# Spreading the second tile's recurrence between the first tile's merge pieces, in a block with two token mixers on eight cores

### What is the reference?

```python
def reference(x, c, ...):
    c_act = jax.nn.silu(c)
    mod = c_act @ w_ada[l] + b_ada[l]                       # (B, 3D)
    shift, scale, gate = jnp.split(mod, 3, axis=-1)
    h = _rmsnorm(x, g_norm[l]) * (1.0 + scale[:, None, :]) + shift[:, None, :]
    z = h @ w_in[l]                                         # (B, S, 8704)
    sc_b, sc_c, sc_v, sc_g, rg_v, rg_g, m_a, m_b = jnp.split(z, split_idx, axis=-1)
    # mixer A: gated short convolution
    u = _causal_dwconv(sc_c * sc_v, sc_conv_w[l], sc_conv_b[l])
    y_a = (sc_b * u * jax.nn.silu(sc_g)) @ sc_w_out[l]
    # mixer B: causal conv4 -> RG-LRU (block-diagonal gates, linear scan), times silu(gate)
    v = _causal_dwconv(rg_v, rg_conv_w[l], rg_conv_b[l])
    y_rg = _rg_lru(v, rg_w_a[l], rg_b_a[l], rg_w_x[l], rg_b_x[l], rg_lambda[l])
    y_b = (y_rg * jax.nn.silu(rg_g)) @ rg_w_out[l]
    g_a = jax.nn.sigmoid(m_a + b_merge[l, 0])
    g_b = jax.nn.sigmoid(m_b + b_merge[l, 1])
    merged = g_a * y_a + g_b * y_b
    x = x + gate[:, None, :] * (merged @ w_out[l])
    return _rmsnorm(x, g_final)
```

### What does the change do?

Tile 1 shares only the merge pieces 4 to 7 with tile 0; its items z0 to z3 and y0 to y3 read reloaded pieces of their own and come last. Tile 1's recurrence (r, g) is spread between tile 0's merge items, the gates G come one or two items later after their R, and the two V items (the rows of the adaLN gate) move from OPEN into PAIR. Tile 1's output projection stands wholly in FOURTH, but for its first item. At the start, the load of tile 1's x moves from ScalarE's queue to SyncE's, behind the first three blocks of tile 0's x and ahead of the fourth; the first cast waits until the third block of x has landed; the saves of the A pieces 0 to 2 wait for tile 1's use of the piece; the loads of the output weights are placed earlier, and tile 3's transposing DMA waits for an item of tile 2. The orders of the other engines follow. `V_POOL` is empty, so the new GpSimd form of `v_first` is never called.

```diff
 NSLOT = 5
 MERGED_1 = 3
 PA_1 = 4
+JOINT_FROM = 4
+WOUT_AT = (("A", 0, 7), ("M", 0, 2))
+LATE_SAVES = 3
+V_POOL = ()
 UB_POOL = (0, 1, 2)
 PA_POOL = (0, 1, 2)
...
 ORDERS = {
     "ACT": (
-        "1324xxxxxxxxhhhhhhhhhcgcgcgcgvrsvrwscwgcgvrstiewvrstiecwffqgcgvrstievwrstiecffwqgcgvrstiewvrstiecfwfgqcgvrstiewvrstfewif"
...
+        "xxx324xxxxxhhhhhhhhhcgcgcgcgvrsvrwscwgcgtievrfsvwrscwtiegfqctigefvrsvrwscwtiegfqctigefvrsvrwscwtiegfqctigefvrsvrwscwtieg"
...
     "SP": (
-        "cxxxxsssssxsssssrssrrsrsksrxxxsxsxxxssssbgtrxoxrxoxoxrorrrxxrotrxxxrorrrrrrrrrxoxorrrrrrrrrrrxxrrxtxrrxroxroxroxrorrrrrr"
...
+        "xxxc1xsssssxsssrsssrsrsssxxrsrsssskxxxsbgxxtrrrxxoorrxxxororrrrxxxrroxrrrrtrrrrrxrxoorxorrrrrrrrrrxxrrxtxrrxroxroxroxror"
...
-OPEN = ("A0 B0 a0 b0 A1 B1 a1 b1 R0 R1 A2 B2 a2 b2 R2 G0 R3 G1 A3 B3 a3 b3 R4 G2 R5 G3 A4 B4 a4 b4 R6 G4 R7 G5 A5 B5 a5 b5 "
-        "R8 G6 R9 G7 V0 r0 G8 r1 G9 A6 B6 a6 b6 V1 r2 g0 r3 g1 A7 B7 r4 g2 r5 g3")
-PAIR = ("Z0 r6 g4 Y0 r7 g5 Z1 r8 g6 Y1 r9 Z2 g7 Y2 g8 a7 b7 g9 z0 Z3 y0 Y3 z1 y1 Z4 Y4 P0@2 P1@2 z2 y2 Z5 Y5 z3 y3 Z6 Y6 "
-        "P2@2 P3@2 z4 y4 Z7 T0@2 Y7 T1@2 L0 L1 z5 T2@2 y5 T3@2 O0 O1 L2 L3 R0@2 O2 R1@2 O3 z6 y6 G0@2 z7 y7")
-THIRD = ("R2 A0 B0 P0 R3 G1 L0@1 O0@1 R4 A1 B1 G2 P1 R5 L1@1 O1@1 A2 B2 G3 R6 P2 A3 B3 G4 R7 P3 A4 B4 G5 R8 A5 B5 T0 G6 R9 A6 T1 B6 G7 "
+OPEN = ("A0 B0 a0 b0 A1 B1 a1 b1 R0 R1 A2 B2 a2 b2 G0 R2 R3 A3 G1 B3 a3 G2 b3 R4 R5 A4 G3 B4 a4 G4 b4 R6 R7 A5 G5 B5 a5 G6 b5 "
+        "R8 R9 A6 G7 B6 a6 G8 b6 r0 G9 r1 A7 B7 r2 ")
+PAIR = ("r3 g0 Z0 g1 Y0 r4 Z1 g2 Y1 r5 g3 a7 b7 Z2 r6 g4 Y2 Z3 r7 g5 Y3 r8 g6 Z4 Y4 r9 g7 V0 Z5 g8 Y5 V1 g9 P0@2 P1@2 Z6 Y6 z4 "
+        "y4 P2@2 P3@2 z5 Z7 y5 T0@2 Y7 T1@2 L0 L1 z6 T2@2 y6 T3@2 z7 y7 O0 O1 L2 L3 z0 y0 R0@2 O2 R1@2 O3 z1 y1 G0@2 z2 y2 z3 "
+        "y3 ")
+THIRD = ("R2 A0 B0 P0 R3 G1 L0@1 O0@1 R4 A1 B1 G2 P1 R5 A2 B2 G3 R6 P2 A3 B3 G4 R7 P3 A4 B4 G5 R8 A5 B5 T0 G6 R9 A6 T1 B6 G7 "
          "A7 T2 G8 B7 T3 G9")
-FOURTH = ("R0 L2@1 L3@1 R1 O2@1 Z0 O3@1 R2 Y0 Z1 G0 R3 Y1 G1 R4 Z2 G2 Y2 R5 Z3 G3 R6 Y3 G4 Z4 R7 G5 Y4 R8 Z5 G6 Y5 R9 Z6 G7 P0 P1 Y6 "
+FOURTH = ("R0 L1@1 R1 O1@1 L2@1 Z0 L3@1 O2@1 R2 Y0 Z1 O3@1 G0 R3 Y1 G1 R4 Z2 G2 Y2 R5 Z3 G3 R6 Y3 G4 Z4 R7 G5 Y4 R8 Z5 G6 Y5 R9 Z6 G7 P0 P1 Y6 "
           "G8 Z7 P2 G9 P3 Y7")
...
         return ("A", 0 if i == 1 else i, j)
     if k in "ZY":
-        return ("M", 0 if i == 1 else i, j)
+        return ("M", 0 if i == 1 and j >= JOINT_FROM else i, j)
...
         def fits(k, key):
             if k >= NSLOT:
                 return key in LEND[k]
-            return k != MERGED_1 or key[0] != "M" or key[1] > 0
+            return k != MERGED_1 or key[0] != "M" or key[1] > 1 or (key[1] == 0 and key[2] < JOINT_FROM)
...
-            if it == ("Y", 1, 0):
+            if it == ("Y", 1, JOINT_FROM):
                 assert MERGED_1 in free
                 free.remove(MERGED_1)
...
-                if key in (("M", 0, 4), ("M", 0, 6)):
-                    put("POOL", "w", "wout", (key[2] - 4) // 2)
+                if key in WOUT_AT:
+                    put("POOL", "w", "wout", WOUT_AT.index(key))
...
+    def all_of(kind, i):
+        return 1 + max(n for it, n in n_of.items() if it[:2] == (kind, i))
+
...
-        def load_x1():
-
-            for s in range(4):
-                e.dma_start(out=x1f[:, s * D:s * D + D], in_=x_d[TT + s * 128:TT + s * 128 + 128, :]).then_inc(sems[f"d_x1_{s}"], 16)
...
+            if m == 0:
+                w.wait_ge(*x_sem(("P", 0, 2)))
...
+            if key[0] == "A" and key[2] < LATE_SAVES:
+                w.wait_ge("zb", count_of("B", 1, key[2]))
...
         def turn(i):
-            w.wait_ge("mb", count_of("Z", i - 2, 7))
+            w.wait_ge("mb", all_of("Z", i - 2))
+            if i == 3:
+                w.wait_ge("zb", count_of("B", 2, 4))
...
+        def load_x1():
+
+            for s in range(4):
+                e.dma_start(out=x1f[:, s * D:s * D + D], in_=x_d[TT + s * 128:TT + s * 128 + 128, :]).then_inc(sems[f"d_x1_{s}"], 16)
```

More of the change, by code:

```diff
@@ L82 @@
     "ACT": (
-        "1324xxxxxxxxhhhhhhhhhcgcgcgcgvrsvrwscwgcgvrstiewvrstiecwffqgcgvrstievwrstiecffwqgcgvrstiewvrstiecfwfgqcgvrstiewvrstfewif"
-        "vsrqtisvrticgeeffcwwqgvrstiewvftserfiqcwgvrstievwfstreifaqbvtrsiewfwvtresfiqwabtsevrfivrswxawbtiexftqeifcgtieafbqxabxaba"
-        "babababababababhhhhhhhhovroswvrsowxabotixaebfvrscwgvrstiewfqosvrcxgxwtivresfcwohhhhghhhhtisvrcgeftiqsvrwcgewftivresfcqgw"
-        "tievrsfcwgtiecfqtigeiftsevfrqsvrabwowvrsowabtievrfswtievrfsqabtiwefvrsawbtievrfsqwtiaebfvrstiewfqvrsawbtiexfxvrsawbtiefq"
@@ L87 @@
[L87 to L90, removed]
@@ L91 @@
-        "wbvrsawbtievrsfwtievrfsqabtiwefvrsawbtievrsfqwtiaebfvrstiewfqvrsabtiwefvrsawbtiefqtiabiteeffqcgucgucougcougcougcougcugcu"
-        "gababababababababoooo"
+        "xxx324xxxxxhhhhhhhhhcgcgcgcgvrsvrwscwgcgtievrfsvwrscwtiegfqctigefvrsvrwscwtiegfqctigefvrsvrwscwtiegfqctigefvrsvrwscwtieg"
+        "fqctigefvrstievrfsqcwwgvrsvwrstieafbtiwefqvrsabtiwefvrstiecfwqgabvrstiewfabvrstiewfqvrstieabwfxxvrstiewfaqtbeiftiefaqbab"
+        "xxabababhhhahbhhhhoaobvrswvrsowxabotieaxbxfabvrscwgvrstiewfqvsrcogwtixvrsecfwgtievrfsqcwgtievrsfcwgtievrsfqcwghtivreshcf"
@@ new lines @@
+        "hwhghhtiehfcqhtigeitfesfvrqsvrabwvroswowabtievrfsowtievrfsqabtiwefvrsawbtievrsfqwtiaebfvrstiewfqvrsabtiwexfxvrsawbtiefqt"
+        "iabixtxeceffguqcughhhhhhhhcogucogucougcougcugcugvrsvrwsawbvrsawbtievrsfwtievrfsqabtiwefvrsawbtievrsfqwtiabefvrstiewfqvrs"
+        "abtixwexfvrsawbtiefqtiabixtxeecffugqcughhhhhhhhocgucogucogucougcugcugvrsvrwsawbvrsawbtievrsfwtievrfsqabtiwefvrsawbtievrs"
+        "fqwtiabefvrstiewfqvrsabtiwexfxvrsabtweifqtiabitxeefcfxugqcughhhhhhhohcgucugocogucogucugcugvrsvrwsawbvrsawbtievrsfwtievrf"
@@ L93 @@
+        "sqabtiwefvrsawbtievrsfqwtiabefvrstiewfqvrsabtiwexfxvrsabtweifqtiabixtxeceffugqcughhhhhhhhcogucogucougcougcugcugvrsvrwsaw"
+        "bvrsawbtievrsfwtievrfsqabtiwefvrsawbtievrsfqwtiabefvrstiewfqvrsabtiwefvrsawbtiefqtiabiteeffqcgucugcougcougcougcougcugcug"
+        "ababababababababoooo"
     ),
     "DVE": (
-        "01425xnxnxnxdxnxnhxnxnndhhhdhhdhpgupbgubpgubpgubvsvsccpgubpgubvsicvsicpumbzgpomgzuobvsicvsipcumbzgpomgzuobvsicvsipcugbmm"
-        "zpozugbovsicvsGcisvmmzzosvpgiouibpccmmzguGbvsoczisoHvimmpczguvbscozsivoimmzzoyvsYcciovsimmczzosyYovivcscxnyiYxnmmzzopigi"
@@ L97 @@
[L97 to L104, removed]
@@ L105 @@
-        "NllONOONN"
+        "01xnxn4x2n5dxnxxhnxnxndnhhhdhhdhpgupbgubpgubpgubvsvsccpgubpgubivscvspciugbmmzpozugboivsvcscpiugbmmzpozugboivsvsccpiugbmm"
+        "zpozugboivsvcscpiugbmmzpozugboivsivsmmpczcugbvszcsooviiycYmmzvsozcyoiYvsipcumbgzmozvsyociYvsyciYmmzvsozicyoYxxvsGcnnimmz"
+        "yoYzGioiHmmzzooyYyxYnxnyYyYyYyYttttONOyNYvsttcvsttOcxnNyOYNixnyxYnyYvscpgubvstictmmzzsvpgcOuibxNsvpncgubivsmmpzzguibvspc"
+        "cgubivsmmpzczguibvspcugbipmuzbmgziistvmmzsztttvcvOsyNYcOcNittvsyYOciNvsmmzyozYciovscivsyYmczmoizovsycYimmzvsozycoiYxxnvs"
@@ new lines @@
+        "ncyiYmmzzooyiixYnxnpgubmmpzuzgbt0otoaTapOgNutbtaTpOgNutbtaTpOuNgbttaTpOuNgbapugbap1ugbavsvsccyYvscivsyYcivsmmzyozYciovsc"
+        "ivsyYmczmoizovsycYimmzvsozyxocnYixvsnciyYmmzzooiyixYnxnpugbmmzpzuogbttoaaTOpNgutbtaTpOgNutbtaTpOgNutbtaTpOuNgbapugbapugb"
+        "avsvsccyYvscivsyYcivsmmzyozYciovscivsyYmczmoizovsycYimmzvsozycoiYxxnvsncyiYmmzzooyiiYxnpxungbmpzumgbtzotoaaTOtNpgtupbTgu"
+        "ObtNtaaTpOgNutbtaTpOgNubpaugbapugbavsvsccyYvscivsyYcivsmmzyozYciovscivsyYmczmoizovsycYimmzvsozycoiYxxnvsncyiYmmzzooyiixY"
@@ L106 @@
+        "nxnpugbmmpzuzgbtotoaaTpOgNutbtaTpOgNutbtaTpOuNgbttaTpOuNgbapugbapugbavsvsccyYvscivsyYcivsmmzyozYciovscivsyYmczmoizovsycY"
+        "immzvsozycoiYvsciyYmmzzooiyiYmmpzzgupbougbotataTpOuNgbtatTpOuNgbtatTpOuNgbtatTpOugbNapugbapugbayYyYyYyYyYyYyYyYttttttOtt"
+        "NOllNOONN"
     ),
     "POOL": (
-        "wwww1wwrhrxxxxwxxxxwwwwwukhhuakaukhhaukwasrswrukhhaukwasrwsrukhhzaukzsarwwsrukhhzaukzsarsrukhhazukzwasrswrwsrzzsrukhhauk"
-        "zsarwzsrukzhshrazsrzzsrwmsrzzmswwrsrxmxzzukhazzxxwmmwwmmwmmwmmmmmllllosrlolsrlloxomxmsrukhasrllzyzyorxuxskshallrukohasru"
@@ L110 @@
-        "khayzsrukzyhasrukhayzyzsrukhaukhyzayzsrlyzlylolzrssromsrmsrzzmsrsrmzzsrmszzmxxsmzzxmxkhzkzhrrkohkohkohkohkkhhsrsrmsrsrms"
-        "rzzmsrsrmzzsrmszrzxmxsrmzzxmxkhzkzhokhkohkohkohkhkhsrsrmsrsrmsrzzmsrsrmzzsrmszrzmxxsrmzzxmkxhkzhzokhkohkohkohkhkhsrsrmsr"
-        "srmsrzzmsrsrmzzsrmszrzmxxsrmzzxmxkhzkzhokhkohkohkohkhkhsrsrmsrsrmsrzzmsrsrmzzsrmszzmsmzzmkzzhkhkohkohkohkohkkmmmmmmmmlll"
+        "1rhrxxwwwwxwwwxxxxxwwwwwukhhuakaukhhaukasrswrukhwahukasrswrukhwhazukzwwasrsrukhhazukzasrswwrukhhazukzasrsrukhhazukzasrws"
@@ new lines @@
+        "wrukzhhsarwzsrmszrzmswwrukhazszrwmsrwwmszrzmxxwsrwzmzzzmxmxmmmmlllloomsrllsrllxoomxxmmsrukhasrllzyzysruokhaxsrukhasruyzz"
+        "ykhasrukhasruyzkyzhasrukhaukhyzayzlsryzylzllrsosrmollsrmosrzzmsrsrmzzsrmszzmxxsmzzxmxkhkzhzrrkohkohkohkohkkhhsrsrmsrsrms"
+        "rzzmsrsrmzzsrmszrzxmxsrmzzxmxkhzkzhokhkohkohkohkhkhsrsrmsrsrmsrzzmsrsrmzzsrmszrzmxxsrmzzmxkxhkzhzokhkhokohkohkhkhsrsrmsr"
```

(62 more changed lines are left out.)

### What does the profiler show before the change?

How to read it: one execution, slowest core, us unless ns; L and a number is a source line. 1 busy time by engine, 2 the same in 40 slices (tenths; PEclk the granted TensorE clock), 3 DMA queues, 4 the chain that set the end, 5 groups by cost and what they waited for, 6 DMA issues and landing times.

```text
span 1461.2 us, 23468 instructions; the slowest of 8 cores (1452.8 to 1461.2 us)
## 1 busy us (share of the span) xinstructions
PE 1382.6 (95%) x6416; PEld 630.5 (43%) x6544; DVE 997.6 (68%) x1477; ACT 862.7 (59%) x1290; POOL 393.4 (27%) x615
## 2 busy tenths in 40 slices
PE   0799999999999999999999999999999999999996
PEld 0444444434444444444444444444444444444442
DVE  1458999831578997877587766877577775777514
ACT  2327689821557778862688437874488635873211
POOL 2233433332435662211122101221022211221013
PEclk9999999999999999999999999999999999999999
DMA  9999994968658346566445664376445774435611
GB/s 201 183 181 213 217 220 129 211 141 181 197 186 239 140 146 211 175 202 209 147 150 178 202 202 149 123 212 210 161 150 175 202 206 150 145 121 175 211 62 72
DMA packets 70327, 255.12 MB, mean 175 GB/s; under 512 B 30004, under 2 KB 30132, under 8 KB 50616
## 3 DMA queue, kind: packets, MB, share of 16 engines
q1 hardware_dynamic: 61208, 219.28, 46.2%
q0 software_dynamic: 8416, 32.25, 14.9%
q10 hardware_dynamic: 576, 2.10, 0.6%
HBM read 240.23 MB, written 39.33 MB: 191 GB/s over the span
## 4 chain that ended last, share of the span: by engine, by line
PE 81%; DVE 7%; issue 5%; DMA 4%; ACT 2%; POOL 1%; DVEq 0%; SPq 0%; ACTq 0%; another core or an unknown queue 0%; POOLq 0%
PE bank L762 54%; PE bank L865 9%; PE bank L859 7%; PE bank L879 7%; DVE vbuf_s L1202 2%; DMA sgb_s<-x 2%; PE bank L845 2%; PE bank L836 2%; DMA ring_s<-wm 1%; PE bank L808 1%; DVE gx_s L1257 1%; DMA ring_s<-wsc 1%; ACT hT_s L941 0%; DVE cmb_s L1228 0%; DVE ubuf_s L1164 0%
## 5 line engine op out<-in xcount | busy, mean ns | idle before, releaser
L762 PE MATMUL bank<-hT_s,ring_s 128*128 128x512 bf16 x3892 | 871.3, 379 | 11.6 <-DMA ring_s<-wm 2.8
L762 PEld LDWEIGHTS bank<-hT_s,ring_s 128*128 128x128 bf16 x3968 | 387.8, 98 | 477.1 <-issue 10.7
L1202 DVE SCALAR_TENSOR_TENSOR vbuf_s<-rbuf_s,cst_s,vbuf_s 128x512 f32<-128x512 f32 x240 | 192.1, 801 | 79.3 <-ACT rbuf_s L973 61.3
L1440 POOL TENSOR_TENSOR merged_s<-ubuf_s,gbuf_s 128x512 bf16<-128x512 f32 x56 | 83.5, 1491 | 205.2 <-DVE gbuf_s L1286 191.6
L865 PE MATMUL bank<-prg_s,ring_s 128*128 128x512 bf16 x588 | 137.8, 379 | 0.6
L950 ACT ACTIVATE pbuf_s<-bank 128x512 f32<-128x512 f32 x64 | 38.1, 596 | 143.5 <-PE bank L762 142.2
L1063 ACT ACTIVATE ubuf_s<-bank,prm_s 128x512 f32<-128x512 f32 x64 | 43.9, 686 | 110.5 <-PE bank L762 110.4
L987 ACT ACTIVATE vbuf_s<-bank,cst_s 128x512 f32<-128x512 f32 x80 | 62.1, 776 | 76.7 <-PE bank L762 72.2
L1278 DVE SCALAR_TENSOR_TENSOR ubuf_s<-ubuf_s,bank 128x512 f32<-128x512 f32 x64 | 43.7, 683 | 91.0 <-PE bank L859 90.9
L859 PE MATMUL bank<-pa_s,ring_s 128*128 128x512 bf16 x422 | 102.0, 381 | 0.5
L1257 DVE TENSOR_TENSOR_SCAN gx_s<-gx_s,hst_s 128x512 f32<-128x512 f32 x80 | 102.5, 1293 | 0.0
(11 more groups left out here) (163 smaller groups left out, 1797.6 us busy)
## 6 DMA issues: line engine op xcount, KB each, us to landing
ring_s<-wsc SPq DMA_DIRECT2D x83, 1024.0 KB, 6.0
ring_s<-wsc SPq DMA_DIRECT2D x48, 1088.0 KB, 5.1
xb_s<-x SPq DMA_DIRECT2D x59, 512.0 KB, 5.5
out<-vbuf_s SPq DMA_DIRECT2D x22, 512.0 KB, 7.1
ring_s<-wall POOLq DMA_DIRECT2D x8, 1024.0 KB, 48.0
wsc<-ring_s SPq DMA_DIRECT2D x8, 1024.0 KB, 12.5
ring_s<-wm POOLq DMA_DIRECT2D x6, 1088.0 KB, 13.4
wsc<-ring_s SPq DMA_DIRECT2D x6, 1088.0 KB, 8.4
```

What stands on the lines that cost most here:

```text
L762: ins = e.matmul(bk[:, :], lhsT=ws[:, o:o + 128], rhs=hT[i % 2][:, kc, :], start=(kc == 0), stop=(kc == 7))
L1202: e.scalar_tensor_tensor(out=v_, in0=rb_[:, t:t + TT], scalar=cst[:, C_RGW + 4 * j + t:C_RGW + 4 * j + t + 1], in1=v_, op0=ALU.mult, op1=A ...
L1440: e.tensor_tensor(out=merged_of(i)[:, j, :], in0=ubuf[u][:], in1=gbuf[u][:], op=ALU.add).then_inc(sems["merge"], 1)
```

### What were the times without the change?

| quantity | before |
|---|---|
| time, median of 3 executions | 1458.8 us (1458.4 to 1460.15) |
| the profiled execution | 1463.01 us; its slowest core's span is 1461.2 us |
| spans of the 8 cores | 1452.8 to 1461.2 us |
| PE (TensorE matmul) busy | 1382.6 us, 95% of the span |
| DVE (VectorE), ACT (ScalarE), POOL (GpSimd) busy | 997.6, 862.7, 393.4 us |
| granted TensorE clock, mean | 0.995 |
| chain that ended last | PE 81%, DVE 7%, issue 5%, DMA 4% |

### Faster or slower?

About level: a run takes 0.29% less time than it did.

| | before | after |
|---|---|---|
| time, median of 12 executions | 1460.51 us | 1455.43 us |
| ratio of the times, 95% interval | | 0.9971 (0.9963 to 0.9980) |
| span of the slowest core, mean over executions | 1457.5 us (15) | 1453.4 us (11) |
| span of the mean core, the same executions | 1454.7 us | 1448.6 us |
| profiled execution: spans of the cores | 1452.8 to 1461.2 us | 1443.3 to 1452.3 us |

The change makes the kernel 0.29% faster, about 4.2 us, where 7.8 us were forecast. The medians of 12 include executions in a slower state that comes with either kernel; the ratio and the spans leave these out. The spans of before come from the chip of the first four experiments (on another chip they were 1457.4 and 1455.1 us), those of after from the executions of this measurement. The idle times are means over six cores whose records are complete, in one execution each.

The account below looks back on a forecast made before the run. TensorE was taken to bound the kernel, busy 1382.6 of 1461.2 us. From 1458.8 us, 6 us for the middle and 2 us for the start were subtracted, giving 1450.8 us; range 1442 to 1460 us.

Parts of the forecast that it names:

- the middle: Tiles 0 and 1, up to 620 us: spreading tile 1's recurrence returns about 6 of 10.3 us of TensorE waits.
- VectorE's load was evened out: Tiles 0 and 1: recurrence between merge items evens VectorE's load, before 38.5 us busy (200 to 240), 7.3 (320 to 360).
- The four added reloads: End of the stage, SyncE's queue: four extra reloads of 1088 KB come ahead of their use; nothing counted.
- the merge piece: Tiles 0 and 1: merge pieces are taken up more slowly; TensorE's 2.8 us wait is among the 10.3 us.
- 2 us for the start: Start: three x blocks land before any cast; the same bytes must precede the first projection, so only 2 us gained.
- The strongest way to the other side: Start: fourth block lands 4 us later, while the spread recurrence returns only 2 us, giving 1461 us; slower had 0.15.

Follow-up runs that it names:

- the first four experiments: Ratios to the kernel before: new start alone 1.0007; changed kernel with old start 0.9968, with early saves 0.9943, with old start and early saves 0.9962.

### Why the prediction had the direction right and the size wrong

**The main cause.** The kernel became faster because the new order of work in tiles 0 and 1, with tile 1's recurrence spread between tile 0's merge items, fills holes of TensorE between 200 and 560 us. Without the new order of loads at the start the change still takes the time to 0.9968 of before (0.9958 to 0.9978), as far as the whole change does (0.9971, 0.9963 to 0.9980). TensorE was idle 13.4 us between 61 and 560 us on the mean core before and 8.4 us after, and the lead in work done grows from 0.2 us at 200 us to 6.6 us at 560 us. Which part of the new order does it (the spread recurrence, tile 1's own merge pieces 0 to 3, the moved V items) no run shows. The gain stopped at 4.2 us because the new start and the late saves of three weight pieces do not go together. With the new start, and these saves issued as soon as the piece has landed, the kernel took 0.9943 and 0.9951 of the time before on two chips, about 7 to 8 us less than before; with the old start, or the late saves, or both, it took 0.9962 to 0.9971.

**Right: the middle returns about 6 us.** The forecast took back 6 of the 10.3 us that TensorE waits in the first 620 us for the copies of the recurrence, for its last product and for a merge piece. With the order of items and merge pieces changed alone the kernel took 0.9962 of the time before, 5.5 us less, in an interval from 2.6 to 8.5 us. TensorE is busy 40.0 of 40 us from 200 to 240 and from 320 to 360 us, where it was short by 1.8 and 3.0 us, and the wait of 2.9 us for the last product of the recurrence is gone. VectorE's load was evened out only in part (38.5 to 35.9 us from 200 to 240 us, 7.3 to 12.5 from 320 to 360). The four added reloads cost nothing, as counted: up to 660 us TensorE waits 0.7 us for reloaded pieces, 0.8 before.

**Wrong within it: the merge piece.** The forecast said that merge pieces would be taken up more slowly and the wait for one of them would shrink. It was 2.8 us before and 3.0 us after, and 4.8 us with early saves. The trace says why. The cast is issued at 294.8 us, right after the item that frees its slot, tile 1's last R (it ends at 294.1 us), and lands 15.9 us later; TensorE had come to the piece at 307.9 us. The recurrence spread between the merge items keeps a slot of the ring longer, and the pieces of the two V items, moved into this stage, take two more slots. The granted clock in this stretch (280 to 320 us) is 0.91 on three cores and 0.96 on three after; before it was 0.96 on four.

**The step that failed: 2 us for the start, and nothing for the late saves beside it.** The sum counted the new start with 2 us, the waits of the middle with 6, and passed over the line by which a save waits until tile 1 has used the piece. Measured, the start returned nothing: alone it took 1.0007 of the time before (0.9997 to 1.0018), and added to the rest of the change it took the ratio from 0.9968 to 0.9971. The late saves cost the difference between the whole change and the same with early saves, 0.0020 to 0.0028 of the time, or 3 to 4 us. These are not two losses to be added. With the old start the late saves cost nothing that can be told from noise (0.9968 with them, 0.9962 without, intervals overlapping), though they make TensorE wait there too (0.9 to 3.3 us by core near 140 us, 0.2 to 0.3 without them). Why the two cost time only together stays open.

How the late saves stop TensorE is seen in part. A save lies on no path of TensorE by itself. But the slot's next cast waits for it, that cast stands in GpSimd's list, and behind it stand copies and products that the recurrence and the convolution need. On the slowest core GpSimd stood 5.8, 4.1 and 1.8 us at such casts between 113 and 134 us (the first for a held save, the others for saves that stand behind it in SyncE's list). TensorE then waited 1.4 to 5.6 us by core near 140 us, with the granted clock down to 0.91 from 120 to 160 us on the worst; with early saves that wait is 0.2 to 0.3 us on every core. The chain that ends in this wait goes back to a save and a waiting cast on five of the eight cores, on one with the old start, and on none with early saves. With two of the waiting casts moved behind the copies the wait fell to at most 2.7 us, and the mean core's span was that with early saves on the same chip (1447.1 and 1446.9 us). The time was still 0.9968 of before, since the slowest core did not follow (1452.6 us for 1449.9); an earlier cast still held GpSimd 5.3 us there.

**How the start lost its 2 us.** The new order did what was expected of it up to the first projection: the fourth block of x lands at 26.5 us instead of 33.7, and the wait for its normalised form falls from 13.1 to 2.9 us. TensorE then waits for the first A piece instead, and the first chunks end only 1.8 us earlier on the mean core (60.7 for 62.5 us). With the start alone the profiled lead of some 2 us lasted until 480 us, and three quarters of it were then lost in a stretch where TensorE waits for VectorE and the granted clock fell on six cores instead of one. With the new order of items and early saves the start may be worth 2 us (0.9943 and 0.9951 against 0.9962), but these intervals overlap, so that is not shown.

The strongest way to the other side, a fourth block landing 4 us later behind tile 1's x, did not come about: it landed some 7 us sooner. The first three blocks, of the same size, landed in 6.7 us while the casts were held back, for 22.9 us before, beside the casts and tile 1's x on a second queue. The Trainium skill, page "DMA: Bandwidth & Descriptors", section "Queues, rings and completion order", says that each DMA engine takes turns between the queues that have work, a packet at a time. The trace agrees in so far as the blocks landed later while other queues had work.

**Left out: the metric is the slowest core.** The forecast summed waits of one core. With the old start and the rest of the change, measured on one chip with the kernel before, the mean core gained 6.6 us and the slowest 4.9: it lay 2.8 us above the mean before and 4.5 us then, and 4.9 us with the whole change. With the new start and early saves it lies 2.7 to 3.0 us above the mean. The differing wait near 140 us is not enough to explain this: with the order of items and merge pieces alone, where that wait is 0.2 to 0.3 us on every core, the slowest core lay 4.7 us above the mean as well. What drives the cores apart stays open.

### What carries over to other kernels?

When a transfer is delayed to make room for others, follow not only who reads its data but who waits for its buffer, and what stands behind that wait in the list of the engine that issues the next transfer. Read a gain off all cores and not off the slowest of two profiles: here the slowest cores showed a start 3.4 us earlier where the mean was 1.8. And a lead won early pays only if every later stage can take it: test it alone before it is put into a sum. Where a change has two parts that touch the same transfers, measure all four combinations: here neither part could be priced without the other.

### What did the hardware show that was not expected?

The same wait can cost one core its clock and another not. With the new order of loads at the start and nothing else changed, TensorE waited 0.79 and 1.4 us for VectorE near 505 us on cores 0, 1 and 5. The next 16 matmuls took 5.30 us on core 0 and 3.61 us on core 1. Core 0:

```profile
505.75 5.30 PE L762 MATMUL bank<-hT_s,ring_s 128*128 128x512 bf16 x16 [1.40 <-DVE ubuf_s L1177]
```

Core 1:

```profile
502.25 3.61 PE L762 MATMUL bank<-hT_s,ring_s 128*128 128x512 bf16 x16 [1.39 <-DVE ubuf_s L1177]
```

The 3.61 us are the clock's higher level (16 such matmuls before the waits took 3.62 us on both cores); 5.30 us is a mixture of the two levels (2.4 and 1.2 GHz), and the granted clock from 500 to 520 us was 0.91 on core 0 and 1.00 on core 1. The Trainium skill, page "TensorE: Matmul & The Clock Gate", Part 1, describes a gate that passes full or half rate by how busy the engine has been; the trace agrees on the two levels. That one core falls and another doesn't after equal waits makes 1.7 us between these two cores, and so can move the metric.
